# Sixteen blocks of the second layer's gate: summed by VectorE instead of multiplied in by TensorE

## The edit

The 16 gate blocks of layer 1 get a kind of their own, "e". VectorE multiplies each with silu(cond) per row and adds it up in `gate` (the second half of `x_seq`, whose first use, the gate of layer 0, is over by then), as it already does for 12 blocks of layer 0's gate; TensorE makes one step with ones of the sum, ahead of the seventh unit of the output projection. Six blocks are loaded one after each of the first six units of the layer, three after pairs among units 40 to 45, one after unit 47, and six one after each of the first six units of the output projection. VectorE adds the first six in `feed(U_CZ)`, after `h1`, the next three in a new `feed(U_P)` between the convolution and the subtraction of the mean, and the last seven in a new `feed(W_UNITS)` after `y_t`. The banks of the gate's rows (`gate1`) are made ahead of units 58 to 61 instead of 52 to 55.

```diff
--- before.py
+++ after.py
@@ -62,13 +62,12 @@
 PLAN += "aaw" + "dw" * 10 + "ddw"
 PLAN += "wwa" * 8 + "wwawwawwaw"
 PLAN += "wa" * 18 + "aw" * 3 + "w" * 4
-PLAN += "a" * 8 + "w" * 48 + "a" * 8 + "w" * 16
+PLAN += "we" * 6 + "w" * 34 + "wwe" * 4 + "we" * 6 + "w" * 10
 A_GATE0, D_GATE0 = 4, KT - 4
-PLAN_COUNTS = {kind: PLAN.count(kind) for kind in "mwad"}
-assert PLAN_COUNTS == {"m": M_PER * PIECES, "w": W_UNITS, "a": A_GATE0 + 3 * KT, "d": D_GATE0}, PLAN_COUNTS
-
-VEC_STEPS = [(i, "sum" if kind == "d" else kind) for i, kind in enumerate(PLAN)
-             if kind in "ma" or i == PLAN.rindex("d")]
+PLAN_COUNTS = {kind: PLAN.count(kind) for kind in "mwade"}
+assert PLAN_COUNTS == {"m": M_PER * PIECES, "w": W_UNITS, "a": A_GATE0 + 2 * KT, "d": D_GATE0, "e": KT}, PLAN_COUNTS
+
+VEC_STEPS = [(i, kind) for i, kind in enumerate(PLAN) if kind in "ma" or i in (PLAN.rindex("d"), PLAN.rindex("e"))]
 
 VECTORS = PIECES + 4
 V_GATE0, V_SCALE1, V_SHIFT1, V_GATE1 = range(PIECES, VECTORS)
@@ -80,7 +79,9 @@
 
 def vector_end(q):
 
-    return M_PER * (q + 1) if q < PIECES else M_PER * PIECES + A_GATE0 + 1 + KT * (q - PIECES)
+    if q < PIECES:
+        return M_PER * (q + 1)
+    return M_PER * PIECES + A_GATE0 + 1 + KT * (q - V_GATE0) if q < V_GATE1 else len(VEC_STEPS)
 
 
 def blocks_before(u):
@@ -110,7 +111,7 @@
 
 LATE = [(10, "u", 0), (18, "u", 1), (26, "u", 2), (34, "u", 3), (46, "mu", 0)]
 LATE += [(47, "var", 0), (48, "zt", 0), (48, "zt", 1), (49, "zt", 2), (50, "zt", 3)]
-LATE += [(52, "gate1", 0), (53, "gate1", 1), (54, "gate1", 2), (55, "gate1", 3)]
+LATE += [(58, "gate1", 0), (59, "gate1", 1), (60, "gate1", 2), (61, "gate1", 3)]
 
 
 def side_uses(kd):
@@ -131,7 +132,7 @@
 
 def ada_of(n):
 
-    return (0, 2, n) if n < A_GATE0 else (1, (1, 0, 2)[(n - A_GATE0) // KT], (n - A_GATE0) % KT)
+    return (0, 2, n) if n < A_GATE0 else (1, (1, 0)[(n - A_GATE0) // KT], (n - A_GATE0) % KT)
 
 
 def hybrid_trunk(nc, role, x_seq, cache_k, cache_v, params, consts, mods, ada_w, ada_b, weights, sinks, biases,
@@ -326,7 +327,7 @@
 
         def sync_program(sp, kd):
             use = use_of(kd)
-            at = {"m": 0, "w": 0, "a": 0, "d": 0}
+            at = {kind: 0 for kind in "mwade"}
             by_slot = []
 
             def feed(w_end):
@@ -336,8 +337,8 @@
                     kind = PLAN[i]
                     if i >= RAW:
                         old, n = by_slot[i - RAW]
-                        if old == "d":
-                            sp.wait_ge(gate_used, n + 1)
+                        if old in "de":
+                            sp.wait_ge(gate_used, n + 1 if old == "d" else D_GATE0 + n + 1)
                         elif old != "w":
                             sp.wait_ge(vec_used, VEC_PLACES.index(i - RAW) + 1)
                         else:
@@ -346,7 +347,7 @@
                     if kind == "m":
                         src = mods[n]
                     elif kind != "w":
-                        layer, part, t = ada_of(n) if kind == "a" else (0, 2, A_GATE0 + n)
+                        layer, part, t = {"a": ada_of(n), "d": (0, 2, A_GATE0 + n), "e": (1, 2, n)}[kind]
                         src = ada_w[layer, t * P:(t + 1) * P, part * D:(part + 1) * D]
                     else:
                         src = weights[n]
@@ -414,14 +415,16 @@
                         pe.wait_ge(cs_ready, 1)
                     elif b == start:
                         pe.wait_ge(vec_ready, q)
-                    if kind == "sum":
-                        pe.wait_ge(gate_used, D_GATE0)
+                    if kind in "de":
+                        pe.wait_ge(gate_used, D_GATE0 if kind == "d" else D_GATE0 + KT)
                     else:
                         pe.wait_ge(raw_in[i % RAW], 16 * (i // RAW + 1))
                     for j in range(4):
                         cols = slice(j * N, (j + 1) * N)
                         t = 4 * (b - start) + j if kind == "m" else b - start
-                        rows, block = (ones[:], gate_sum) if kind == "sum" else (cs_cols[:, t], raw[:, i % RAW])
+                        rows, block = cs_cols[:, t % KT], raw[:, i % RAW]
+                        if kind in "de":
+                            rows, block = ones[:], gate_sum if kind == "d" else gate
                         end = pe.matmul(vec_acc[REP * j:REP * (j + 1)], rows, block[:, cols],
                                         start=(b == start), stop=(b == vector_end(q) - 1))
                     end.then_inc(vec_used, 1)
@@ -690,7 +693,6 @@
                     elif name == "mu":
                         mean_over_channels("mu", conv_done)
                     elif name == "var":
-                        vectors(blocks_before(U_P) - 4)
                         mean_over_channels("var", squares_in)
                     elif name == "zt":
                         turn_z(i)
@@ -951,7 +953,7 @@
                 while at[1] < w_end:
                     i, u = at[0:2]
                     at[0] += 1
-                    if PLAN[i] == "d":
+                    if PLAN[i] in "de":
                         add_to_gate(i, at[3])
                         at[3] += 1
                     if PLAN[i] != "w":
@@ -968,13 +970,14 @@
 
             def add_to_gate(i, n):
 
-                block, factor = raw[:, i % RAW], cs[:, A_GATE0 + n:A_GATE0 + n + 1]
+                t, total = (A_GATE0 + n, gate_sum[:]) if n < D_GATE0 else (n - D_GATE0, gate)
+                block, factor = raw[:, i % RAW], cs[:, t:t + 1]
                 dve.wait_ge(raw_in[i % RAW], 16 * (i // RAW + 1))
-                if n == 0:
-                    dve.tensor_scalar(gate_sum[:], block, factor, None, ALU.mult).then_inc(gate_used, 1)
+                dve.drain()
+                if n in (0, D_GATE0):
+                    dve.tensor_scalar(total, block, factor, None, ALU.mult).then_inc(gate_used, 1)
                 else:
-                    dve.drain()
-                    dve.scalar_tensor_tensor(out=gate_sum[:], in0=block, scalar=factor, in1=gate_sum[:], op0=ALU.mult,
+                    dve.scalar_tensor_tensor(out=total, in0=block, scalar=factor, in1=total, op0=ALU.mult,
                                              op1=ALU.add).then_inc(gate_used, 1)
 
             def copies_to(q_end):
@@ -1244,6 +1247,7 @@
 
                 return bank[:, 0:out].unsqueeze(1).broadcast_to([P, n, out])
 
+            feed(U_P)
             bank = bank_of("mu", 0)
             whole = convT[:, :, 0:out]
             dve.tensor_tensor(whole, whole, over_tiles(bank, KT), ALU.add).then_inc(free("mu", 0), 1)
@@ -1271,6 +1275,7 @@
                 dve.scalar_tensor_tensor(out=y2T[:, 4 * j:4 * j + 4, 0:out], in0=gated, scalar=0.25, in1=bank,
                                          op0=ALU.mult, op1=ALU.mult).then_inc(free("zt", j), 1)
                 dve.drain().then_inc(y2_ready, 1)
+            feed(W_UNITS)
             copies_to(VECTORS)
             for j in range(4):
                 bank = bank_of("gate1", j)
```

## The program it belongs to

```python
def modulation(cond, w, b):
    m = (jax.nn.silu(cond) @ w + b)[:, None, :]
    return jnp.split(m, 3, axis=-1)

for layer in range(DEPTH):                      # DEPTH = 2, D_MODEL = 2048
    shift, scale, gate = modulation(c, ada_w[layer], ada_b[layer])
    h = rms_norm(x, norm_g[layer]) * (1 + scale) + shift
    ...                                         # layer 0: attention, layer 1: conv_mixer
    x = x + gate * out
y = rms_norm(x, final_g)

def conv_mixer(h, w_in, dw, dw_b, ln_g, ln_b, w_out):
    a, g, z = jnp.split(h @ w_in, 3, axis=-1)
    u = a * jax.nn.sigmoid(g)
    u = lax.conv_general_dilated(u, dw[:, None, :], ...) + dw_b      # 31 taps, by channel
    y = jax.nn.silu(layer_norm(u, ln_g, ln_b)) * jax.nn.silu(z)
    return y @ w_out
```

## Where the time went without the edit

| | |
|---|---|
| measured time, median of 3 | 697.71 us (696.8 to 699.43) |
| the profiled execution's own time | 695.28 us |
| span of cores 0, 2, 4, 6 in it | 693.2, 689.1, 692.1, 692.7 us |
| span of the idle cores | 618.8 to 620.3 us |
| core 0, 440 to 560 us: VectorE busy | 109.7 of 120 us |
| core 0, 580 to 600 us: TensorE busy / VectorE busy | 0.99 / 18.74 of 20 us |
| core 6, 450 to 590 us: TensorE busy / VectorE busy | 140.0 / 100.6 of 140 us |
| core 6, DMA share at 400 to 450 / 490 to 590 / 630 to 650 us | 1.00 / 0.83 to 0.90 / 1.00 |

### Its profile

The page is one execution under the profiler, slowest core; times in us unless marked ns, Lnnn a source line. Parts: engine busy times, 40 slices in busy tenths (PEclk is TensorE's granted clock), DMA queues, the critical chain, the costliest instruction groups (busy, mean ns, idle before and its releaser), DMA issues.

```text
span 692.7 us, 7405 instructions; the slowest of 8 cores (618.8 to 693.2 us)
## 1 busy us (share of the span) xinstructions
PE 634.6 (92%) x2758; PEld 372.4 (54%) x2758; DVE 392.2 (57%) x543; ACT 227.0 (33%) x350; POOL 2.7 (0%) x6
## 2 busy tenths in 40 slices
PE   0788888899999999889999997999999999989994
PEld 0455545588875667556666664544444444434331
DVE  1134324597777776775766665304988988362103
ACT  2231212454427755556656643100000010160002
POOL 0000000000000000000000000000000000000001
PEclk9999989999999999999999999999999999999998
DMA  7999999999999999999999999999988888969911
GB/s 227 422 413 422 419 411 419 422 420 419 377 421 419 388 422 423 420 397 317 338 334 339 345 415 404 418 421 420 308 294 306 284 285 308 305 244 423 409 53 41
DMA packets 34620, 247.20 MB, mean 357 GB/s; under 512 B 4016, under 2 KB 4016, under 8 KB 4880
## 3 DMA queue, kind: packets, MB, share of 16 engines
q1 hardware_dynamic: 34576, 246.64, 91.2%
HBM read 245.92 MB, written 0.70 MB: 356 GB/s over the span
## 4 chain that ended last, share of the span: by engine, by line
PE 81%; DMA 10%; DVE 3%; ACT 1%; issue 1%; SPq 1%; DVEq 1%; ACTq 0%
PE acc L489 32%; PE acc L494 9%; PE acc L496 9%; PE vec_acc L425 9%; PE acc L495 8%; DMA w_raw<-in_mods 8%; PE acc L451 2%; DMA w_raw<-in_weights 2%; PE side L601 2%; DVE w_lo L966 2%; PE side L621 2%; PE acc L452 1%; PE acc L453 1%; PE side L528 1%; PE side L515 1%
## 5 line engine op out<-in xcount | busy, mean ns | idle before, releaser
L966 DVE TENSOR_TENSOR w_lo<-w_raw,w_hi 128x1024 fp32r<-128x1024 f32 x136 | 160.6, 1222 | 57.4 <-ACT w_hi L727 53.4
L489 PE MATMUL acc<-w_raw,h 128*128 128x512 f32 x384 | 166.0, 593 | 0.0
L727 ACT ACTIVATE w_hi<-w_raw 128x1024 fp32r<-128x1024 f32 x136 | 136.7, 1050 | 60.2 <-DMA w_raw<-in_weights 50.2
L489 PEld LDWEIGHTS acc<-w_raw,h 128*128 128x128 f32 x384 | 72.5, 190 | 88.4 <-issue 88.0
L425 PE MATMUL vec_acc<-w_raw,cond_cols 128*32 128x512 f32 x672 | 87.0, 618 | 29.6 <-DMA w_raw<-in_mods 29.1
L494 PE MATMUL acc<-w_hi,seq_hi 128*128 128x512 f32 x224 | 92.7, 414 | 3.3 <-DVE w_lo L966 3.3
L496 PE MATMUL acc<-w_hi,seq_lo 128*128 128x512 f32 x224 | 88.7, 396 | 0.0
L495 PE MATMUL acc<-w_lo,seq_hi 128*128 128x512 f32 x224 | 88.3, 394 | 0.0
L494 PEld LDWEIGHTS acc<-w_hi,seq_hi 128*128 128x128 f32 x224 | 42.4, 189 | 30.1 <-issue 11.4
L489 PE MATMUL acc<-w_raw,y_t 128*86 128x512 f32 x128 | 56.1, 593 | 1.4 <-issue 1.4
L1221 DVE TENSOR_TENSOR products<-u_t,params 128x2666 f32<-128x2666 f32 x16 | 47.0, 2937 | 15.9 <-ACTq L898 14.3
(11 more groups left out here) (143 smaller groups left out, 521.2 us busy)
## 6 DMA issues: line engine op xcount, KB each, us to landing
w_raw<-in_weights SPq DMA_DIRECT2D x132, 1024.0 KB, 9.1
w_raw<-in_ada_w SPq DMA_DIRECT2D x64, 1024.0 KB, 9.2
w_raw<-in_mods SPq DMA_DIRECT2D x32, 1024.0 KB, 13.0
x_seq<-in_x_seq SPq DMA_DIRECT2D x2, 1024.0 KB, 6.1
bias<-in_biases SPq DMA_DIRECT2D x1, 1536.0 KB, 12.4
final_g<-in_final_g SPq DMA_DIRECT2D x1, 1024.0 KB, 13.8
cache_k_rows<-in_cache_k SPq DMA_DIRECT2D x1, 640.0 KB, 11.5
v<-in_cache_v SPq DMA_DIRECT2D x1, 640.0 KB, 12.8
```

The costliest lines, as they stand in the source:

```text
L489: end = pe.matmul(out, rows, half_of(raw, W_LOADS[u], n)[:, cols], start=(kt == 0), stop=(kt == KT - 1))
L727: act.activation(w_hi[:, hi_slot(n)], half_of(raw, i, n), ACT.Copy).then_inc(hi_ready, 1)
L966: dve.tensor_tensor(half_of(w_lo, i, n), half_of(raw, i, n), w_hi[:, hi_slot(n)].bitcast(F32), ALU.subtract).then_inc(lo_ready, 1)
```

## Expected

TensorE bounds the latent cores, VectorE core 0, and the later core counts: latent cores minus 4 us, core 0 minus 4.7, plus 7.1, minus 2.1, plus 7, about plus 5. Forecast 702.5 us, range 696.5 to 707.

## Measured

The kernel now needs 1.2% more time.

| | before | after |
|---|---|---|
| measured time, median | 698.46 us (696.8 to 699.43, 4 runs) | 706.74 us (705.69 to 708.63, 4 runs) |
| ratio | | 1.0124, 95% interval 1.0093 to 1.0155 |
| the profiled execution's own time | 695.28 us | 707.0 us |
| span of cores 0, 2, 4, 6 in it | 693.2, 689.1, 692.1, 692.7 us | 705.2, 696.9, 693.6, 697.0 us |
| span of core 0, median of all measured executions | 694.7 us (39) | 705.0 us (4) |

The kernel is 8.3 us slower. The direction and the range of the prediction held; its size, 4.8 us, was little over half. Core 0 is 10.3 us slower and the latent cores are slower too, not faster as forecast. The time moves by less than core 0 because before any of the four working cores could be the last (core 0 in 10 of 39 executions), and now it is always core 0.

The account below looks back on a forecast made before the run.

Parts of the forecast that it names:

- the latent cores: Latent cores: 7 to 8 us of steps and some 3 us around the variance saved, 6 us paid last: minus 4 us.
- this mechanism: Core 0, last stage: seven last additions begin only when y_t is finished, holding slots of the ring until then: plus 7 us.
- the assumed 9.6: Core 0, output projection: y_t is finished some 9.6 us after the projection starts.
- the three additions in the open: Core 0, after the convolution: three VectorE additions stand in the open, 7.1 us.
- The step that failed: Convolution layer: 15 of 16 steps leave TensorE, about 1.04 us each; core 0's sum is about plus 5 us.
- The gain at the start: Core 0, turning of the rows: TensorE no longer waits for the eighth gate block, 4.7 us earlier.
- The six additions themselves: Core 0: the first six additions (14 us) fit into VectorE's idle time before the first GLU product.
- The start of the output projection: Core 0: held at 620.35 by the wait for a block, it can start near 618.2, minus 2.1 us.
- 10 to 11 had been counted: Latent cores, before the output projection: 7 to 8 us of steps ahead of the layer and some 3 us around the variance.
- the forecast had 6: Latent cores, last stage: they pay 6 us.
- the other side: Last stage: if loads land fast enough to lose only 1 to 2 us there, the time is about 696 us.

## Afterwards

### Why the time rose by 8.3 us and not by 4.8

**The main cause is in the last stage.** VectorE adds the last seven gate blocks only when `y_t` is finished, because its program has them there, and until then they hold slots of the ring. On core 0 no load was issued from 617.77 to 636.69 us, TensorE waited for the units behind them and for the last sum, and the output projection took 70.3 us instead of 60.4, plus 9.9. With the same additions and only these seven blocks moved to behind units 52 to 58 it took 63.3 us, and the kernel 702.3 instead of 706.7 us. The prediction named this mechanism and priced it at 7 us; it measured 9.9. Of the missing 2.9 us, 1.7 are the clock: the first unit took 5.37 us instead of 3.67, and the end of `y_t`, on which all else hangs, came 11.3 us after the start instead of the assumed 9.6. Behind it VectorE stood idle for 2.6 us ahead of its last addition, whose block had not landed; that this makes the other 1.2 us was not tested.

**The second cause is the three additions in the open.** The prediction had 7.1 us for them; the profile shows 7.2 (597.03 to 604.20 us). With these three blocks given back to TensorE as steps the output projection started 8.8 us earlier, and core 0's span fell by 7.0 us, more than the 4.5 that moving the seven blocks gave. It is put second because the change also takes steps and a wait for a block out of the way ahead of the output projection, so that against the kernel before the start came only 2.4 us later.

**The step that failed: the sum kept every duration of TensorE as it was.** It counted the steps taken away as time won, and put nothing for the work behind the waits that they leave. Those steps had kept the clock up. The profile after shows a granted clock of 0.50 (1.2 GHz) at 404 to 408 and at 612 to 616 us and 0.65 at 624 to 628, each time behind a wait of 3.3 to 4.6 us in which steps had stood; before, it was 1.00 behind the steps that stood there (at 404 to 408 and 608 to 612 us). Three pieces of core 0's path grew: the turning of the rows from 3.77 to 6.67 us, the unit behind the variance from 3.45 to 5.83, the first unit of the output projection from 3.67 to 5.37. That is 2.9 + 2.4 + 1.7 = 7.0 us. In the two profiled executions core 0's last update moved from 680.78 to 693.07 us, 12.3 us later, where the sum had 5: the clock's 7.0 are nearly all of the gap. That it is the clock was tested: with twelve dummy steps at the places of these waits the granted clock stayed at 1.00, the three pieces took 3.84, 3.44 and 3.63 us, core 0's span fell by 6.2 us, and the kernel took 702.1 instead of 706.7 us. The Trainium skill, "TensorE: Matmul & The Clock Gate", section "Part 1: The HAM clock gate (the "warmup" mystery)", says that TensorE's clock is halved by default and released by activity. By that rule a wait in the place of steps can halve the clock of the work behind it; this trace agrees, with 0.50 at 404 to 408 us behind a wait of 3.64 us and 1.00 where steps stood.

**The gain at the start was too large.** Forecast were 4.7 us for core 0. The scales were ready as read (402.07 + 0.29 us) and TensorE started at once, 4.9 us earlier, but gave 2.9 back by the clock: the first unit came 2.0 us earlier (409.08 for 411.10). With the six early additions alone, and two steps left ahead of the layer, core 0 was 2.7 us faster, and the time the same (697.5 us). The six additions themselves cost nothing, as forecast: VectorE was done with them at 428.4 us and had its first GLU product at 437.2.

**The start of the output projection had the wrong sign.** Forecast was 2.1 us earlier, it came 2.4 us later (622.79 for 620.35): 2.9 us from the turning of the rows and 2.4 us from the unit behind the variance, which sets the last quarter of the SiLU gate. Without these 5.3 us it would, by subtraction, have been about 2.9 us earlier. With the dummy steps, 3.57 us of them right ahead of it, it came at 619.27 us, 1.1 us earlier than before.

**The latent cores were forecast 4 us faster and are 3.8 us slower** (slowest of them 699.5 for 695.7 us, medians). The 7 us of steps ahead of the layer were not theirs to win. Core 6 before the change (the first row from VectorE's timeline, the others from the chain of waits):

```profile
434.35 0.29 DVE L1182 TENSOR_SCALAR rstd_diag<-consts,small 128x128 f32<-128x128 f32 x1
...
431.05 7.11 PE vec_acc L425 x64
438.16 3.77 PE side L655 x32
441.93 34.34 PE acc L489 x80
```

The scales were ready at 434.6 us, 3.5 us ahead of the turning at 438.16, and that is all that could be won. The chain of core 6 after the change shows what the steps had covered:

```profile
430.63 0.69 DVE tmp L1170
...
433.89 0.30 DVE rstd_diag L1185
434.23 6.43 PE side L658 x32
440.66 34.34 PE acc L492 x80
```

The last update and the statistics of the rows run from 430.63 to 434.2 us, and the turning then takes 6.43 us instead of 3.77; the layer's first unit came 1.3 us earlier. The chain before had shown TensorE only, since the steps hid that wait. Core 6 started the output projection 5.9 us earlier (617.39 for 623.28 us), where 10 to 11 had been counted, and took 70.6 us instead of 60.3 from there to its last update, plus 10.2 where the forecast had 6, with a wait of 10.19 us for a gate block. With the seven blocks moved behind the units the slowest latent core fell from 699.5 to 691.8 us; the dummy steps left it at 699.2.

**What stood in the way of the other side.** The case of about 696 us (its own terms, 2.1 us won at the start and 1 to 2 lost, give 696.6 to 697.6) needed a last stage that loses 1 to 2 us. But the slots were held for 18.9 us, and with the loads then issued close together a block that stood behind four others landed 9.8 us after its issue, where a lone one had taken 5.

With both late measures, the seven blocks behind the units and three blocks given back to TensorE, the kernel took 695.8 us, ratio 0.9965 (0.9943 to 0.9987) to the kernel before. So the held slots and the additions in the open, with the lower clock that goes with them, make up the loss; nothing of its size is left over, though the turning of the rows and the first unit of the output projection still took 6.5 us each there. How the lower clock splits between its three places in time was not measured one by one, only all three at once.

### What to carry to other kernels

A block in a shared ring belongs to the engine that frees it: ask when, in that engine's own program order, it will be read, and place it in the stream no more than the ring's depth ahead of that moment. Work taken off TensorE won little here where TensorE then waited for something else (2.0 of 4.9 us at the turning of the rows), and elsewhere it cost: read what ended the wait behind it, and the granted clock, before the steps are counted as a gain. When several cores end together, sum each one's own path; a chain that shows one engine throughout may be hiding the next one's chain right beneath it.

### What was not expected of the hardware

Twelve dummy steps of TensorE made the kernel 4.7 us faster (702.08 for 706.74 us). Behind three waits of 3.3 to 4.6 us of TensorE on core 0 the granted clock was 0.50 to 0.65 over the next 4 us, and pieces of 3.5 to 3.8 us at full clock took 5.4 to 6.7 us. Behind a fourth, of 3.75 us within the output projection, it was 0.77 at 645 to 650 us, and two units took 8.76 us where the two ahead of the wait had taken 7.03. In the run with three blocks given back TensorE had no wait at the variance: a step of 1.87 us, a unit and the variance (1.00 us) followed one another from 597.2 us, and the unit behind it (3.45 us) ran at full clock.
